# Hybrid encoder layer on eight cores: states and rotation ahead of attention, q projections between the output tiles

**Profile.** How to read it: one execution, slowest core, us unless ns; L and a number is a source line. 1 busy time by engine, 2 the same in 40 slices (tenths; PEclk the granted TensorE clock), 3 DMA queues, 4 the chain that set the end, 5 groups by cost and what they waited for, 6 DMA issues and landing times. The chain is left out here.

```text
span 1061.6 us, 20298 instructions; the slowest of 8 cores (1050.0 to 1061.6 us)
## 1 busy us (share of the span) xinstructions
PE 873.0 (82%) x7400; PEld 488.9 (46%) x7400; DVE 541.9 (51%) x967; ACT 370.5 (35%) x590; POOL 351.9 (33%) x303
## 2 busy tenths in 40 slices
PE   1557786588788777565869999999999999999997
PEld 1234443334434435433436665445556445666543
DVE  7989795455856837637312232542223363223255
ACT  5556336344456457244241231211122112113120
POOL 2589121380272361451400023431005142002243
PEclk9968897678779889787879999999999999999999
DMA  9773707921804404107569994219865315866021
GB/s 239 170 169 84 139 21 156 183 43 79 200 21 147 113 26 144 63 26 228 154 139 238 236 201 81 80 59 205 156 101 92 72 74 140 157 101 100 6 75 80
DMA packets 52592, 127.30 MB, mean 120 GB/s; under 512 B 9360, under 2 KB 25488, under 8 KB 52496
## 3 DMA queue, kind: packets, MB, share of 16 engines
q0 software_dynamic: 16592, 45.91, 27.7%
q1 hardware_dynamic: 35904, 80.09, 22.8%
HBM read 143.10 MB, written 30.10 MB: 163 GB/s over the span
## 5 line engine op out<-in xcount | busy, mean ns | idle before, releaser
L1914 PE MATMUL BIG<-d_hT,d_wgu 128*128 128x256 bf16 (+1 forms) x1376 | 233.0, 328 | 6.7 <-DVE d_actT L2017 6.7
L1914 PEld LDWEIGHTS BIG<-d_hT,d_wgu 128*128 128x128 bf16 x1376 | 135.4, 98 | 97.3 <-issue 8.0
L1926 PE MATMUL d_down<-d_wdn,d_actT 128*128 128x512 bf16 x792 | 171.4, 379 | 0.0
L2017 DVE TENSOR_TENSOR d_actT<-BIG,d_sgq 128x512 bf16<-128x512 f32 (+1 forms) x88 | 49.0, 558 | 169.7 <-PE BIG L1914 157.4
L1926 PEld LDWEIGHTS d_down<-d_wdn,d_actT 128*128 128x128 bf16 x792 | 77.5, 98 | 92.8
L1914 PE MATMUL ACC<-d_hT,d_wgu 128*128 128x256 bf16 (+1 forms) x688 | 118.0, 325 | 0.5 <-DVE d_actT L2017 0.5
L2042 POOL DMA_DIRECT2D d_wgu<-w_gate_up x62 | 33.0, 533 | 255.7 <-PE BIG L1914 167.3
L1945 ACT ACTIVATE d_sgq<-BIG 128x512 bf16<-128x512 f32 (+1 forms) x88 | 43.0, 490 | 169.1 <-PE BIG L1914 161.5
L580 PE MATMUL ACC<-tT,w_inb 128*128 128x512 bf16 (+1 forms) x288 | 80.2, 437 | 22.1 <-ACT tT L960 8.0
L1914 PEld LDWEIGHTS ACC<-d_hT,d_wgu 128*128 128x128 bf16 x688 | 67.2, 98 | 44.8 <-issue 1.0
L562 PE MATMUL TP<-identb,xb 128*128 128x128 bf16 x416 | 39.8, 258 | 57.3 <-ACT xb L931 38.4
(11 more groups left out here) (208 smaller groups left out, 1306.9 us busy)
## 6 DMA issues: line engine op xcount, KB each, us to landing
d_wgu<-w_gate_up POOLq DMA_DIRECT2D x66, 512.0 KB, 7.1
z_sc<-xr SPq DMA_DIRECT2D x18, 512.0 KB, 4.7
d_r1q<-z_sc SPq DMA_DIRECT2D x18, 512.0 KB, 12.5
xt<-xprev SPq DMA_DIRECT2D x16, 512.0 KB, 9.2
xt<-xmain SPq DMA_DIRECT2D x16, 512.0 KB, 7.0
xr<-xmain SPq DMA_DIRECT2D x16, 512.0 KB, 11.6
y_main<-d_yo SPq DMA_DIRECT2D x16, 512.0 KB, 2.6
wdn_bf<-w_down POOLq DMA_DIRECT2D x11, 512.0 KB, 11.5
```

Source lines behind the costliest of these rows:

```text
L1914: ins = pe.matmul(gu_bank(u, g)[:, 0:cn], lhsT=wgu[b][:, kt, g * 128:(g + 1) * 128], rhs=hT[p % 2][:, kt, c0:c0 + cn], start=kt == 0, stop ...
L1926: ins = pe.matmul(dnb[h][:], lhsT=actT[:, j, n * 128:(n + 1) * 128], rhs=wdn[:, j, h * 512:(h + 1) * 512], start=j == 0, stop=j == NJ - 1)
L2017: dv.tensor_tensor(out=actT[:, j, c0:c0 + cn], in0=gu_bank(u, 1)[:, 0:cn], in1=sgq[u % 2][:, 0:cn], op=ALU.mult).then_inc(am, 1)
```

**Timings so far.**

| what | us |
|---|---|
| median of 3 runs | 1057.66 |
| the profiled execution | 1063.18 |
| its span, slowest core (4) | 1061.6 |
| TensorE busy | 873.0 (82%) |
| VectorE busy | 541.9 (51%) |
| ScalarE busy | 370.5 (35%) |
| GpSimd busy | 351.9 (33%) |
| TensorE busy between 340 and 500 us | 108.1 of 160 |

**Task.**

```python
def trunk_layer(x, attn, h0_re, h0_im, ...):          # x is already layer-normed
    proj = x @ w_in
    q, k, v, u = jnp.split(proj, [512, 640, 768], axis=-1)
    a, new_k, new_v = attn(q, k, v)                   # sliding window, own chunk of 64 and two before it, sinks
    s, new_re, new_im = s5_mixer(u, h0_re, h0_im, ...) # complex diagonal states, scan over positions,
                                                      # y = Re(C h) + D u, GELU, then y * sigmoid(y @ w_glu + b)
    mix = jnp.concatenate([a, s], axis=-1) @ w_out
    h = layer_norm(ALPHA * x + mix, ln1_g, ln1_b)
    g, up = jnp.split(h @ w_gate_up, 2, axis=-1)
    f = (silu(g) * up) @ w_down
    return layer_norm(ALPHA * h + f, ln2_g, ln2_b), new_k, new_v, new_re, new_im
```

**Change tried.** TensorE issues the states of strip s and the first mixing tile of strip s - 1 ahead of attention(s), and the mixing tiles inside attention move forward by one. VectorE rotates by the tables ahead of attention too; scans and turns follow it. The u projections of strip s + 1 come before the output tiles, a q projection after each output tile, k and v beside the GLU. The statistics of strip s + 2 stand ahead of the skip sums. The turned h goes to the x buffer `tT` (`hTb` is gone), so the turned x of a later strip waits for h's store. GpSimd takes two residual tiles, then the roots of strip s + 2, then the other tiles; its weight casts come last. Loads of x no longer wait for the states.

```diff
 # TensorE, attention(s)
                     if s == NPREV:
                         proj(s + 1, FILL[0])
+                    else:
+                        states(s)
+                        mix(s - 1, 0)
                     scores(s, 0, 0)
                     scores(s, 0, 1)
                     for m in range(4):
-                        if s > NPREV:
-                            mix(s - 1, m)
-                        elif m > 0:
+                        if s > NPREV and m < 3:
+                            mix(s - 1, m + 1)
+                        elif s == NPREV and m > 0:
                             proj(s + 1, FILL[m])
...
 # scores(s, 0, .)
-                        pe.wait_ge(s_fr, max(1, s - NPREV))
+                        pe.wait_ge(s_fr, s - NPREV + 1)
 # TensorE, the loop over strips
                     attention(s)
-                    states(s, (0,))
                     if s + 1 < NSTRIP:
-                        transposes("x", s + 1, (3,))
-                    states(s, (1, 2, 3))
-                    if s + 1 < NSTRIP:
-                        attn_tr(s, 3)
-                        kv_out(s + 1, kvo_first(s + 1))
-                        proj(s + 1, Q_GROUPS + KV_GROUPS)
-                        kv_out(s + 1, kvo_last(s + 1))
-                        proj(s + 1, U_GROUPS[:1])
+                        proj(s + 1, U_GROUPS)
                     else:
                         transposes("h", s - 1)
-                    ssm_out(s)
+                    for ct in range(4):
+                        ssm_out(s, (ct,))
+                        if s + 1 < NSTRIP:
+                            proj(s + 1, (4 + ct,))
...
 # VectorE, the loop over strips
+                    if s < SAMP:
+                        rotate(s)
+                    else:
+                        states_samp()
+                    z1(s - 1, 0)
+                    if s < SAMP:
+                        rotate_sums(s)
                     for m in range(4):
-                        if s > NPREV:
-                            z1(s - 1, m)
+                        if m < 3:
+                            z1(s - 1, m + 1)
                         if m < TILES[s]:
                             norm(s, m)
...
                     if s < SAMP:
-                        rotate(s)
                         for half in range(2):
                             scan_half(half)
                             turn_half(s, half)
                         carry(s)
                     else:
-                        states_samp()
-                    y_skip(s)
+                        recur_samp()
                     if s + 2 < NSTRIP:
                         ln0_stats(s + 2)
+                    y_skip(s)
                     cat_ssm(s)
                     if s + 2 < NSTRIP:
                         ln0_means(s + 2)
...
 # ScalarE, turning x and h into tT
-                    gi, dst = (0, tT) if kind == "x" else (2, h_turned(s))
+                    gi = 0 if kind == "x" else 2
+                    dst = tT
...
+                        if s > NPREV + 2:
+                            act.wait_ge(hT_o, 16 * (s - NPREV - 2))
...
 # GpSimd
-                    residual(s)
+                    residual(s, range(2))
+                    if NPREV < s and s + 2 < NSTRIP:
+                        ln0(s + 2)
+                    residual(s, range(2, TILES[s]))
```

More of the change, by code:

```diff
@@ L75, in proj_groups @@
     return [("u", c) for c in range(4)]
-U_GROUPS, Q_GROUPS, KV_GROUPS = [0, 1, 2, 3], [4, 5, 6, 7], [8, 9]
+U_GROUPS = [0, 1, 2, 3]
+BESIDE_GLU = ((), (8,), (9,))
 def kvo_first(s):
@@ L100 @@
     ACC_SEQ += [(("pv", 4, _m, kv), "dve") for kv in range(2)]
-ACC_SEQ += [(("ssm", 4, c), "dve") for c in range(4)]
-ACC_SEQ += [(("proj", 5, n), "act") for n in (4, 5)] + [(("glu", 4, c), "act") for c in (0, 1)]
-ACC_SEQ += [(("proj", 5, 6), "act")] + [(("glu", 4, c), "act") for c in (2, 3)] + [(("proj", 5, 7), "act")]
+for _c in range(4):
+    ACC_SEQ += [(("ssm", 4, _c), "dve"), (("proj", 5, 4 + _c), "act")]
+ACC_SEQ += [(("glu", 4, c), "act") for c in range(4)]
 for _s in range(5, NSTRIP):
+    ACC_SEQ += [(("mix", _s - 1, 0, h), "dve") for h in range(2)]
     for _m in range(4):
-        if _s > 4:
-            ACC_SEQ += [(("mix", _s - 1, _m, h), "dve") for h in range(2)]
+        if _m < 3:
+            ACC_SEQ += [(("mix", _s - 1, _m + 1, h), "dve") for h in range(2)]
         if _m < TILES[_s]:
@@ L110 @@
     if _s + 1 < NSTRIP:
+        ACC_SEQ += [(("proj", _s + 1, n), "act") for n in U_GROUPS]
+    for _c in range(4):
+        ACC_SEQ += [(("ssm", _s, _c), "dve")]
+        if _s + 1 < NSTRIP:
+            ACC_SEQ += [(("proj", _s + 1, 4 + _c), "act")]
+    if _s + 1 < NSTRIP:
         ACC_SEQ += [(k, "act") for k in kvo_first(_s + 1)]
[L112 to L115, removed]
     for _h in range(2):
         if _s + 1 < NSTRIP:
-            ACC_SEQ += [(("proj", _s + 1, U_GROUPS[1 + _h]), "act")]
+            ACC_SEQ += [(("proj", _s + 1, n), "act") for n in BESIDE_GLU[_h]]
         ACC_SEQ += [(("glu", _s, c), "act") for c in (2 * _h, 2 * _h + 1)]
     if _s + 1 < NSTRIP:
-        ACC_SEQ += [(("proj", _s + 1, U_GROUPS[3]), "act")]
+        ACC_SEQ += [(("proj", _s + 1, n), "act") for n in BESIDE_GLU[2]]
+        ACC_SEQ += [(k, "act") for k in kvo_last(_s + 1)]
 ACC_SEQ += [(("mix", SAMP, _m, h), "dve") for _m in range(2) for h in range(2)]
@@ L318, in _front @@
             y32 = [skips.enter_context(nc.sbuf_tensor("y32_%d" % i, [128, 512], F32)) for i in range(4)]
-        hTb = sb("hTb", [128, KT, 512], BF16)
-        sb("MG_rest", [128, 576], F32)
+        hold = sb("MG_rest", [128, 2624], F32)
         p_ssm, p_bc, p_cn, p_g = sem("ld_ssm"), sem("ld_bc"), sem("ld_const"), sem("ld_gain")
@@ L366, in kslot @@
             return 4 * p + m if m >= 0 else 4 * (1 - p) + 3
-        def h_turned(s):
-            return hTb if s < SAMP - 1 else tT
         def acc_bank(key):
@@ L387, in wait_acc_free, with last_proj @@
             eng.wait_ge(acc_act if ACC_ENG[n] == "act" else acc_dve, ACC_FREE[n])
+        def last_proj(s):
+            if s >= NPREV + 2:
+                return (kvo_last(s) or [("proj", s, 9)])[0]
+            return ("proj", s, {NPREV - 1: 5, NPREV: 9, NPREV + 1: 7}.get(s, 3))
         def pv_key(P):
@@ L461, in store_hT @@
                     c0 = row0(s) * 128
-                    sp.dma_start(out=dr["hT"][:, :, c0:c0 + WID[s]], in_=h_turned(s)[:, :, 0:WID[s]]).then_inc(hT_o, 16)
+                    sp.dma_start(out=dr["hT"][:, :, c0:c0 + WID[s]], in_=tT[:, :, 0:WID[s]]).then_inc(hT_o, 16)
                 def store_z1(s):
@@ L508, in _ @@
                     if s + 2 < NSTRIP:
-                        sp.wait_ge(s_mm, s - NPREV + 1)
                         for m in range(TILES[s + 2]):
@@ L654, in states @@
                         if s > NPREV:
-                            pe.wait_ge(at_ex, 2 * (row0(s) + TILES[s]))
+                            pe.wait_ge(at_ex, 2 * row0(s))
                         else:
@@ L744, in attn_tr, with ssm_out @@
                     ins.then_inc(tp_mm, 1)
-                def ssm_out(s):
+                def ssm_out(s, cts=range(4)):
                     W, nch = WID[s], WID[s] // T
-                    for ct in range(4):
+                    for ct in cts:
                         bank = take_acc(("ssm", s, ct))
@@ L799, in ffn_early @@
                         pe.wait_ge(w_in[j], 16)
-                        pe.wait_ge(s_fr, NSTRIP - NPREV)
+                        pe.wait_ge(at_ex, 2 * (row0(SAMP) + TILES[SAMP]))
                         if u == 2:
@@ L836, in attention @@
                     if NPREV < s < SAMP:
-                        transposes("x", s + 1, (1, 2))
+                        transposes("x", s + 1, (1, 2, 3))
+                        attn_tr(s, 3)
                 pe.wait_ge(id_in, 16)
@@ L885, in _ @@
                 attention(NPREV)
-                ssm_out(NPREV)
-                proj(5, (4, 5))
+                for ct in range(4):
+                    ssm_out(NPREV, (ct,))
+                    proj(5, (4 + ct,))
                 glu(NPREV, 0)
-                proj(5, (6,))
                 glu(NPREV, 1)
-                proj(5, (7,))
                 for s in range(NPREV + 1, NSTRIP):
                     attention(s)
-                    states(s, (0,))
                     if s + 1 < NSTRIP:
-                        transposes("x", s + 1, (3,))
-                    states(s, (1, 2, 3))
-                    if s + 1 < NSTRIP:
-                        attn_tr(s, 3)
-                        kv_out(s + 1, kvo_first(s + 1))
-                        proj(s + 1, Q_GROUPS + KV_GROUPS)
-                        kv_out(s + 1, kvo_last(s + 1))
-                        proj(s + 1, U_GROUPS[:1])
+                        proj(s + 1, U_GROUPS)
                     else:
                         transposes("h", s - 1)
-                    ssm_out(s)
+                    for ct in range(4):
```

(93 more changed lines are left out.)

**Forecast.** The prediction put nearly all the gain on TensorE's path: 10 + 3 + 4 = 17 us, some 4 more for the samples' rotation, less 8 added, so 13 us faster. It gave 1044 us, range 1028 to 1062.

**After the run.** New time over old: 1.0198, so slower.

The changed kernel took 1077.49 us (median of 4 runs, 1075.69 to 1080.56) against 1056.93 us for the kernel before in the same comparison: a ratio of 1.0198, 95% interval 1.017 to 1.0226, or 20.6 us slower. All eight cores are slower: their spans are 1062.5 to 1078.7 us, against 1050.0 to 1061.6 us.

What follows compares the result with a forecast made beforehand.

Steps and rivals of the forecast that it cites:

- the forecast's list of what the change adds: Scores waiting for products, 1 to 2 us in each of four strips; h's store, 1 or 2 us in two: 8 us.
- most of the 15.2 us: TensorE, 340 to 500 us: of 10.1 us for skip sums and 5.1 for turned states, 5 us stay, about 10 go.
- the way to the slower side: Statistics of strip s + 2, about 6 us, ahead of skip sums, and rotation stop TensorE longer: about 1066 us; slower 0.19.
- GpSimd's roots: Head of strip 7: VectorE's 6.89 us stop should go, and with it 3.4 of TensorE's 4.1 us; summed as 3.
- 4 of the 6.2 us: Sample strip: residual tiles ahead of the mask's clearing begin earlier, so perhaps 4 of 6.2 us waiting for probabilities go.
- some 4 us more: Samples' rotation leaves the tail: some 4 us go beyond the 17 us of the other gains.
- Scores behind the rotation: Scores wait for 4.7 us of products, covered by one 3.6 us mixing tile: 1 to 2 us in each of four strips.
- The wait for the store of turned h: Turned h shares the x buffer, so two strips wait for its store, 1 or 2 us each.
- the expected 10 us: The skip-sum and turned-state waits' share of the predicted gain, about 10 of the 17 us.

Runs made afterwards that it cites:

- both faults mended: The changed kernel with the cache-row store behind the residual loads and u stacking, and the statistics behind the skip sums: 1050.59 us, ratio 0.9925 to the kernel before.

**Why the prediction was wrong.**

The forecast was 13 us faster, 1044 us; the change made the kernel 20.6 us slower, outside the range.

**The main cause, which the forecast did not have at all, is SyncE's queue.** The change moved one kv tile, the first samples' cache rows, from ahead of the q projections to behind the last one. SyncE's store of these rows stood ahead of strip 7's residual loads and of the stacking of the samples' u. SyncE issues in order, so both waited with it: 29.2 us in its queue. Before the change the store waited 5.6 us there and its place was harmless; the change delayed it and also put the samples' states ahead of attention, where their input is needed at once. TensorE waited 9.2 us for the stacked u, and 5.8 us for the probabilities whose mask GpSimd cleared only after its late residual. With the store alone moved behind the two, the kernel took 1059.28 us, ratio 1.0008 instead of 1.0198: 20.1 us less, as much as the whole loss. The failed step is the forecast's list of what the change adds: it had the scores' wait for the rotation and the shared x buffer, and nothing for the transfers that feed the samples' states and the residual, because the change was read by compute engines alone. The Trainium skill says under "Trainium Architecture — The Big Picture", section "Inside one NeuronCore", that each engine has its own instruction stream and engines meet only through semaphores. The trace agrees for SyncE, and shows what follows for its stream: one wait of 29.2 us held twenty transfers that did not depend on it.

**That most of the 15.2 us of TensorE's waits for the skip sums and the turned states would go, all but 5 us.** Nearly right in the stretch that was read, wrong as a whole. The 15.2 us were waits between 340 and 500 us, and there 7.0 us were left, all for the skip sums. But strip 5 lies ahead of that stretch, and in it the wait for the skip sums grew from 4.1 to 9.8 us, because the statistics of a later strip, 8.3 us long there, stand ahead of the first skip sum. With these alone put behind the sums the kernel took 1068.03 us, 10.1 us less than the whole change, and the wait in strip 5 fell from 9.76 to 1.40 us. The forecast had named this order, as the way to the slower side, and then left its price out of the sum: "about 6 us", with no term of its own.

**That the slower side would come from these statistics and from the rotation ahead of attention, at 1066 us.** Half right. The statistics cost 10 us, 7.5 of it in strip 5 and 1.9 in strip 6, but with them in place and the store moved the kernel stood level with the one before. Alone they would not have made it slower.

**GpSimd's roots.** The change lets GpSimd form the roots of a later strip's layer norm after two residual tiles and not after all four. The mechanism was right: VectorE's stop of 6.9 us at the head of strip 7, where it waited for these roots, is gone. The size was low. The forecast counted 3 us, from TensorE's wait of 3.4 us in strip 7; TensorE's same wait in strip 6, 1.9 to 2.7 us, was not counted, as it came ahead of 340 us. Put into the kernel before by itself this part took 1050.95 us against 1057.63, ratio 0.9939, 6.4 us.

**That 4 of the 6.2 us in which TensorE waited for the samples' probabilities would go, as the residual tiles ahead of the mask's clearing begin earlier.** Wrong: 5.8 us stayed, since the residual began at 448.12 us, released by a late load. With the store moved it began at 428.93 us and the wait vanished. The row was also read as typical where it was not: in the kernel before, this wait was 6.2 us on three cores and 2.2 us on the other five.

**That some 4 us more would go where the samples' rotation leaves the tail.** The wait went and the time did not. TensorE's wait of 3.8 us for the samples' turned states, in their first output tile, is gone on every core. But the gaps around these tiles in which TensorE waits for its own instructions (last section) grew from 3.4 to 4.5 us on a core to 10.4 to 16.9, and were still 9.1 to 15.6 us with both faults mended. The sample strip of the mended kernel took 63.4 us against 63.8 before the change.

**Scores behind the rotation, 1 to 2 us in each of four strips.** About right in strips 6 and 7, where the scores waited 2.0 to 2.2 us on nearly every core, and in the sample strip, with 0.9 to 2.4 us on most; low in strip 5, with 1.8 us on the slowest core and 3.2 to 4.9 us on the other seven. The wait for the store of turned h, 1 or 2 us in two strips, was smaller: ScalarE waited 0.9 us in two on the slowest core.

**What the move is worth without its faults.** With both mended the kernel took 1050.59 us, ratio 0.9925, hardly better than the roots alone. Set beside the kernel with the roots alone on one core, TensorE's waits for skip sums and turned states fell by 15.6 us, and 18.6 us came instead for the rotation ahead of the scores (9.3), the x transposes that lost the states between them (5.4) and the GELU ahead of the GLU (3.9). All its waits together fell by 6.0 us, from 103.5 to 97.5. That the expected 10 us were exchanged for new waits is read from two traces of the same core; no run took the parts of the new order one by one, so this part of the account is argued and not shown.

**What to carry to other kernels.**

When work is moved, follow its result to every queue that waits for it, DMA queues included: a store that nobody needs must not stand in an in-order queue ahead of a load that somebody needs, and a wait there that was free becomes dear when its reader moves forward. A row of work that is put ahead of the operation which frees a bank needs a term in the sum, not only a mention. Waits have to be read over every strip that the change touches: a stretch that began at 340 us left out strip 5, where the change cost most ahead of the samples. A wait that was moved off a chain has to be weighed against what then loses its cover: here transposes without states between them, scores behind the rotation.

**What the runs showed of the hardware that was not expected.**

TensorE's output tiles of the sample strip, and the first feed-forward products behind them, stand in gaps that the profile lays to "issue", that is, to no wait that it shows, and these were longer after the change: 5.2, 6.7 and 5.0 us on core 5, from 507 to 530 us, where the kernel before had one gap of 4.1 us on core 4. They stay when both faults are mended (5.9, 5.7 and 2.3 us on core 1). TensorE's timeline before (core 4) and after (core 5):

```profile
510.49 0.32 PE L765 MATMUL ACC<-Hb,Cmod 128*32 128x32 bf16 x19 [4.10 <-issue]
```

```profile
512.00 0.61 PE L770 MATMUL ACC<-Hb,Cmod 128*32 128x32 bf16 x54 [5.20 <-issue]
...
520.77 0.35 PE L770 MATMUL ACC<-Hb,Cmod 128*32 128x32 bf16 x22 [6.67 <-issue]
...
529.51 1.44 PE L813 MATMUL BIG<-d_hT,d_wgu 128*128 128x512 bf16 x3 [5.05 <-issue]
```

By all that the traces show, TensorE waits there for its own instructions. The gaps stand at fixed places of its instruction stream, one every 256 instructions: counted over all recorded instructions of core 5, the three after the change are ahead of instructions 8891, 9148 and 9403. And the page after lists a DMA queue for instructions (packets, MB, share of the engines' time):

```profile
q8 instruction: 62, 1.02, 0.4%
```

Each of its packets has 16 KB; three of them ended at 510.64, 519.47 and 528.42 us on core 5, and the gaps ended 1.1 to 1.4 us later. The six profiled executions hold 204 gaps over 1 us at such places, on the cores whose traces are complete, and each ended 1.1 to 2.2 us behind such a packet; the gaps were up to 7.9 us long. Gaps open where 256 instructions run in little time: in the sample strip such a block ran in about 2 us. In strip 4, where a q projection now stands between two output tiles, gaps of 6.5 and 4.5 us (core 4) became 1.3, 0.4 and 1.5 us (core 5). In the sample strip the kernel before had no gap at the first of these places, which came 1 us behind the 3.8 us wait for the turned states that the change took away.

The stretches with these gaps, of the kernel after and of the mended one (length; busy us and counts of TensorE's matmuls and weight loads, VectorE, ScalarE and GpSimd; granted clock, DMA share, GB/s):

```profile
493.00:531.00 38.00, 12.82 (x426) 9.30 (x427) 12.96 (x26) 13.07 (x17) 14.65 (x11) 0.56 0.94 206
```

```profile
472.00:500.00 28.00, 11.72 (x424) 8.51 (x425) 8.08 (x14) 8.94 (x14) 12.83 (x8) 0.50 0.94 196
```

The DMA engines were busy for 0.94 of both, against 0.74 from 494 to 516 us before, where the same tiles ran. This fits instructions that come later when transfers crowd. So does the time from one of these places to the start of the next instruction packet, over the same 204 gaps: 2.4 us (median of 60) where the DMA engines were less than 0.3 busy in between, 4.4 us (median of 114) where they were over 0.9. But no run took the transfers away, and it stays open. The granted clock does not set them apart: it was 0.56 and 0.50 here and 0.53 in the stretch before, at or near the lower level of 1.2 GHz, in the mended kernel after a wait of 9.1 us for ScalarE.
